# Start order, third-tile banks and SBUF map of an eight-core decoder layer

## The diff under test

At the start: the norm vectors are the first DMA on SyncE's queue, x chunk 0 the second; pieces 0 and 1 come as halves between x chunks 1, 2, 4 and 6, and ScalarE and VectorE split them by halves; piece 2 and the constants follow x. 14 matmuls on a zeroed tile run on TensorE before the first real one. Up tile 2 of the first FFN gets banks 4 and 5, so it has no bank in common with tiles 0 and 1; the sums of squares move from k == 2 to k == 6 of tile 1, and the spreading from tile 1 k == 4 to tile 2 k == 3. The T5 bias rows are computed after pieces 5 to 9 (before: 3 to 8). On GpSimd the bias tables wait for piece 4 and the copy of the rotation table stands ahead of the bias loads. The SBUF map: `dil_q`, `hid_pack`, `mla_qr` and the rotation's scratch lie over other buffers, the ring has 14 slots, and 16 later slots follow (6, 4, 4, and 2 over `bias`). The scratch for software DMA descriptors falls from 8192 to 4096.

```diff
-RAW, SPLIT, AHEAD = 11, 4, 3
+RAW, SPLIT, AHEAD = 14, 4, 3
-DMA_SCRATCH = 8192
-FIRST_AT = {0: 0, 3: 1, 6: 2}
+DMA_SCRATCH = 4096
+FIRST_AT = {1: (0, 0), 2: (0, 1), 4: (1, 0), 6: (1, 1)}
+WARM_UP = 14
-ACT_SLOTS, MLA_SLOTS, LOGIT_SLOTS = 3, 4, 3
-ACT_SLOTS_FROM, MLA_SLOTS_FROM, LOGIT_SLOTS_FROM = S["gates"] + 11, S["gates"] + 18, S["gates"] + 34
+ACT_SLOTS, MLA_SLOTS, LOGIT_SLOTS, BIAS_SLOTS = 6, 4, 4, 2
+ACT_SLOTS_FROM, MLA_SLOTS_FROM, LOGIT_SLOTS_FROM = S["gates"] + 14, S["gates"] + 24, S["gates"] + 39
+BIAS_SLOTS_FROM = LOGIT_SLOTS_FROM + LOGIT_SLOTS
...
+        def split_half_hi(act, s, half):
+            act.wait_ge(raw_loaded[s] if half else half_loaded[s], 16)
+            nc.scalar.activation(half_piece(w_hi, s, half), half_piece(raw_ring, s, half), ACT.Copy).then_inc(
+                hi_ready if half else first_hi, 1)
+        def split_half_lo(dve, s, half):
+            dve.wait_ge(hi_ready if half else first_hi, s + 1)
+            nc.vector.tensor_tensor(half_piece(w_lo, s, half), half_piece(raw_ring, s, half), half_piece(w_hi, s, half).bitcast(F32),
+                                    ALU.subtract).then_inc(lo_ready if half else first_lo, 1)
+        def up_banks(u):
+            return 4 if u == 2 else 2 * ((u + (u > 2)) % 2)
...
         @block.sync
+            sp.dma_start(gains[:, :], gains_in).then_inc(gains_loaded, 16)
             for k in range(KM):
                 if k in FIRST_AT:
-                    load(FIRST_AT[k])
+                    s, half = FIRST_AT[k]
+                    name, at, _ = SOURCE[s]
+                    sp.dma_start(half_piece(raw_ring, s, half),
+                                 weights[name][at, :, half * (PIECE // 2):(half + 1) * (PIECE // 2)]).then_inc(
+                        raw_loaded[s] if half else half_loaded[s], 16)
                 sp.dma_start(x[:, k, :], x_t[k]).then_inc(x_loaded[k], 16)
+            load(2)
             sp.dma_start(const[:, :], tables).then_inc(const_loaded, 16)
+            load(3)
+            load(4)
...
         @block.gpsimd
-            pool.wait_ge(x_loaded[KM - 2], 16)
+            pool.wait_ge(raw_loaded[4], 16)
...
         up_tile(a, j):
-                gate, up = bank[2 * (u % 2)][:, :], bank[2 * (u % 2) + 1][:, :]
-                if u >= 2:
-                    pe.wait_ge(up_taken, u - 1)
+                gate, up = bank[up_banks(u)][:, :], bank[up_banks(u) + 1][:, :]
+                if u >= 3:
+                    pe.wait_ge(up_taken, max(u - 1, 1) - (u < 5))
...
-                        if u == 1 and k == 2:
+                        if u == 1 and k == 6:
                             pe.wait_ge(const_loaded, 16)
                             pe.wait_ge(sumsq_added, KM)
                             token_sums(7, 0, (sumsq,)).then_inc(norm_full, 1)
-                        if u == 1 and k == 4:
+                        if u == 2 and k == 3:
                             spread(1, 6, first_columns)
...
+            pe.wait_ge(warm_ready, 1)
+            for n in range(WARM_UP):
+                nc.tensor.matmul(bank[7][:, 0:P], work[:, 3, 0:P], work[:, 3, 0:P], start=True, stop=True, skip_group_check=True)
...
         @block.scalar
-            act.dma_start(gains[:, :], gains_in).then_inc(gains_loaded, 16)
-            act.wait_ge(gains_loaded, 16)
             for k in range(KM):
-                if k in FIRST_AT:
-                    split_hi(act, FIRST_AT[k])
+                if k == 0:
+                    act.wait_ge(gains_loaded, 16)
                 act.wait_ge(x_loaded[k], 16)
                 round_chunk(k, G_FFN1)
+                if k % 2 == 0:
+                    split_half_hi(act, k // 4, k // 2 % 2)
+            split_hi(act, 2)
...
-ROW_PART_AFTER = {3 + n: n for n in range(len(ROW_PARTS))}
+ROW_PARTS = ROW_PARTS[2:] + ROW_PARTS[:2]
+ROW_PART_AFTER = {5: (0,), 6: (1,), 7: (2,), 8: (3,), 9: (4, 5)}
```

More of the change, by code:

```diff
@@ L158, in _lay_out_slots @@
     fresh = {s: s for s in range(RAW)}
-    for first, slots in ((ACT_SLOTS_FROM, ACT_SLOTS), (MLA_SLOTS_FROM, MLA_SLOTS), (LOGIT_SLOTS_FROM, LOGIT_SLOTS)):
+    for first, slots in ((ACT_SLOTS_FROM, ACT_SLOTS), (MLA_SLOTS_FROM, MLA_SLOTS), (LOGIT_SLOTS_FROM, LOGIT_SLOTS),
+                         (BIAS_SLOTS_FROM, BIAS_SLOTS)):
         fresh.update({first + n: len(fresh) + n for n in range(slots)})
@@ L321, in decoder_layer @@
         mix_mla = sb("mix_mla", [P, PAIRS, P], F32R)
+        turns = shared("turns", [P, SEQ])
+        position_i = shared("position_i", [P, SEQ], I32)
+        give_back()
+        raw_bias = shared("raw_bias", [P, BIAS_SLOTS, PIECE])
+        give_back()
         bias = sb("bias", [P, PAIRS * KEYS])
@@ L335, in decoder_layer @@
         lq = sb("lq", [P, KQ, OWN])
-        dil_q = sb("dil_q", [P, GROUPS, PAIRS, P])
         own_pack = sb("own_pack", [P, KM, P], F32R)
@@ L340, in decoder_layer @@
         w_lo = sb("w_lo", [P, SPLIT, PIECE], F32R)
-        turns = dil_q[:, 0, :, :].rearrange("p a n -> p (a n)")
-        position_i = dil_q[:, 1, :, :].rearrange("p a n -> p (a n)").bitcast(I32)
         stage = work
@@ L373, in decoder_layer @@
         mix_dil = shared("mix_dil", [P, PAIRS, P], F32R)
-        hid_pack = shared("hid_pack", [P, KF, P], F32R)
         raw_act = shared("raw_act", [P, ACT_SLOTS, PIECE])
-        shared("pad_act", [P, 2 * KM * SEQ - 2 * KM * OWN - PAIRS * P - KF * P - ACT_SLOTS * PIECE])
+        shared("pad_act", [P, 2 * KM * SEQ - 2 * KM * OWN - PAIRS * P - ACT_SLOTS * PIECE])
         mla_k = shared("mla_k", [P, PAIRS, SEQ])
@@ L386, in decoder_layer @@
         mla_q = shared("mla_q", [P, PAIRS, P])
-        mla_qr = shared("mla_qr", [P, PAIRS, P])
+        dil_q = shared("dil_q", [P, GROUPS, PAIRS, P])
         give_back()
@@ L391, in decoder_layer @@
         probs_t = shared("probs_t", [P, 2, KEY_BLOCKS * P])
+        mla_qr = shared("mla_qr", [P, PAIRS, P])
         give_back()
@@ L396, in decoder_layer @@
         raw_mla = shared("raw_mla", [P, MLA_SLOTS, PIECE])
-        merged_pack = shared("merged_pack", [P, KM, P], F32R)
         ffn_pack = shared("ffn_pack", [P, KM, P], F32R)
-        merged = shared("merged", [P, KM, OWN])
-        gated = shared("gated", [P, 2, KM, OWN])
         x2 = shared("x2", [P, KM, OWN])
@@ L403, in decoder_layer @@
         square2 = shared("square2", [P, KM, P])
+        merged_pack = shared("merged_pack", [P, KM, P], F32R)
+        merged = shared("merged", [P, KM, OWN])
+        gated = shared("gated", [P, 2, KM, OWN])
+        give_back()
+        shared("before_hid_pack", [P, 3 * KM * SEQ + MLA_SLOTS * PIECE + 2 * KM * P + 2 * KM * OWN])
+        hid_pack = shared("hid_pack", [P, KF, P], F32R)
         give_back()
@@ L415, in decoder_layer @@
         mix_columns, first_columns, ckv_columns = (columns[:, a:a + BLOCKS] for a in (0, BLOCKS + 2, 2 * BLOCKS + 2))
-        raw_loaded = [sem(f"raw_loaded{i}") for i in range(RAW + ACT_SLOTS + MLA_SLOTS + LOGIT_SLOTS)]
+        raw_loaded = [sem(f"raw_loaded{i}") for i in range(RAW + ACT_SLOTS + MLA_SLOTS + LOGIT_SLOTS + BIAS_SLOTS)]
+        half_loaded = [sem("half_loaded0"), sem("half_loaded1")]
+        first_hi, first_lo, warm_ready = sem("first_hi"), sem("first_lo"), sem("warm_ready")
         hi_ready, lo_ready, piece_done = sem("hi_ready"), sem("lo_ready"), sem("piece_done")
@@ L465, in raw, with half_piece @@
             slots = [raw_ring[:, n, :] for n in range(RAW)]
-            for tensor, count in ((raw_act, ACT_SLOTS), (raw_mla, MLA_SLOTS), (raw_logits, LOGIT_SLOTS)):
+            for tensor, count in ((raw_act, ACT_SLOTS), (raw_mla, MLA_SLOTS), (raw_logits, LOGIT_SLOTS), (raw_bias, BIAS_SLOTS)):
                 slots += [tensor[:, n, :] for n in range(count)]
             return slots[SLOT[s]][:, 0:WIDTH[s]]
+        def half_piece(tensor, s, half):
+            return tensor[:, s, half * (PIECE // 2):(half + 1) * (PIECE // 2)]
+        def split_half_hi(act, s, half):
[6 more added lines that the diff above has]
+                                    ALU.subtract).then_inc(lo_ready if half else first_lo, 1)
         def split_hi(act, s):
@@ L546, in load @@
                 sp.dma_start(raw(s), weights[name][at, :, column:column + WIDTH[s]]).then_inc(raw_loaded[SLOT[s]], 16)
+            sp.dma_start(gains[:, :], gains_in).then_inc(gains_loaded, 16)
             for k in range(KM):
                 if k in FIRST_AT:
-                    load(FIRST_AT[k])
+                    s, half = FIRST_AT[k]
[3 more added lines that the diff above has]
+                        raw_loaded[s] if half else half_loaded[s], 16)
                 sp.dma_start(x[:, k, :], x_t[k]).then_inc(x_loaded[k], 16)
+            load(2)
             sp.dma_start(const[:, :], tables).then_inc(const_loaded, 16)
-            sp.dma_start(position_i, positions.to_broadcast([P, SEQ])).then_inc(position_loaded, 16)
-            for s in range(len(FIRST_AT), S["end"]):
+            load(3)
+            load(4)
```

(36 more changed lines are left out.)

## The computation

```python
x = x + 0.5 * swiglu(rms_norm(x, ffn1_norm), ffn1_w_gate, ffn1_w_up, ffn1_w_down)      # D_FF = 2816
h = rms_norm(x, mix_norm)
c_q, c_kv, k_rope, q_d, k_d, v_d, g_a, g_b = split(h @ w_in)
y_a = MLA(c_q, c_kv, k_rope) @ w_br_mla               # 8 heads, causal
y_b = dilated_mixture(q_d, k_d, v_d, rel_bias) @ w_br_dil   # 3 groups of 8 heads, T5 bias
x = x + (sigmoid(g_a + b_a) * y_a + sigmoid(g_b + b_b) * y_b) @ w_out
x = x + 0.5 * swiglu(rms_norm(x, ffn2_norm), ffn2_w_gate, ffn2_w_up, ffn2_w_down)
return rms_norm(x, norm_final)
```

## Baseline

| | |
|---|---|
| time, median of 3 runs | 670.81 us (668.21 to 684.73) |
| profiled execution, its own time | 670.3 us |
| span of the profiled core (slowest; the others 660.5 to 665.9) | 668.2 us |
| PE busy (TensorE matmul) | 639.7 us, 96% |
| DVE busy (VectorE) | 394.2 us, 59% |
| ACT busy (ScalarE) | 311.9 us, 47% |
| DMA moved | 117.05 MB, mean 175 GB/s |
| granted TensorE clock, mean of the core | 0.983 |

### Its profile

One profiled execution on the slowest core, in us unless ns is written; L12 is line 12 of the kernel. 1 busy time (PEld: TensorE's weight loads), 2 busy tenths in 40 slices (PEclk: granted clock), 3 DMA queues, 4 the chain that ended last, 5 costly groups with the idle time before them and its releaser, 6 DMA issues.

```text
span 668.2 us, 7581 instructions; the slowest of 8 cores (660.5 to 668.2 us)
## 1 busy us (share of the span) xinstructions
PE 639.7 (96%) x2936; PEld 516.6 (77%) x2936; DVE 394.2 (59%) x517; ACT 311.9 (47%) x416; POOL 25.0 (4%) x50
## 2 busy tenths in 40 slices
PE   4899999799999999999999999999999998899995
PEld 3777788687888888888888888888878876677873
DVE  3655554244323345444435456877685889889986
ACT  5632233122122233332233435766554777698874
POOL 0100104200000000000001110000000000000000
PEclk9999999799999999999999999999999999799998
DMA  8982299423443232222233433999552999999991
GB/s 238 281 287 89 53 89 147 90 63 107 135 149 127 94 95 75 69 64 73 79 117 95 144 116 124 291 302 305 172 185 83 313 335 324 332 315 332 336 324 61
DMA packets 35603, 117.05 MB, mean 175 GB/s; under 512 B 4872, under 2 KB 5256, under 8 KB 35568
## 3 DMA queue, kind: packets, MB, share of 16 engines
q1 hardware_dynamic: 33696, 113.49, 54.2%
q0 software_dynamic: 1728, 3.05, 4.4%
q10 hardware_dynamic: 144, 0.03, 0.1%
HBM read 115.32 MB, written 1.23 MB: 174 GB/s over the span
## 4 chain that ended last, share of the span: by engine, by line
PE 79%; DMA 9%; DVE 3%; issue 3%; ACT 2%; POOL 2%; SPq 1%; DVEq 0%; ACTq 0%
PE bank L661 27%; PE bank L718 6%; PE bank L719 6%; PE bank L696 6%; PE bank L697 6%; PE bank L698 6%; PE bank L770 3%; DMA skew<-t_row 3%; DMA raw_ring<-in_down 3%; DMA raw_ring<-in_ffn_up 3%; PE bank L716 2%; PE bank L708 2%; PE bank L709 2%; PE bank L710 2%; POOL bias L585 2%
## 5 line engine op out<-in xcount | busy, mean ns | idle before, releaser
L487 DVE TENSOR_TENSOR w_lo<-raw_ring,w_hi 128x1024 fp32r<-128x1024 f32 (+2 forms) x174 | 198.9, 1159 | 216.5 <-ACT w_hi L479 215.3
L479 ACT ACTIVATE w_hi<-raw_ring 128x1024 fp32r<-128x1024 f32 (+2 forms) x174 | 171.9, 1002 | 193.1 <-PE bank L661 78.9
L661 PE MATMUL bank<-act_hi,w_hi 128*128 128x512 f32 x352 | 111.9, 400 | 9.3 <-ACT act_hi L1064 9.3
L661 PE MATMUL bank<-act_lo,w_hi 128*128 128x512 f32 x352 | 110.6, 396 | 0.0
L661 PE MATMUL bank<-act_hi,w_lo 128*128 128x512 f32 x352 | 110.2, 395 | 0.0
L661 PEld LDWEIGHTS bank<-act_hi,w_hi 128*128 128x128 f32 x352 | 66.9, 193 | 25.9 <-issue 12.4
L661 PEld LDWEIGHTS bank<-act_lo,w_hi 128*128 128x128 f32 x352 | 67.5, 192 | 14.4 <-DVE act_lo L1349 0.2
L661 PEld LDWEIGHTS bank<-act_hi,w_lo 128*128 128x128 f32 x352 | 67.4, 192 | 14.4
L696 PE MATMUL bank<-hid_hi,w_hi 128*128 128x512 f32 x176 | 68.6, 390 | 1.0 <-DVE hid_lo L1409 1.0
L697 PE MATMUL bank<-hid_lo,w_hi 128*128 128x512 f32 x176 | 68.5, 389 | 0.0
L698 PE MATMUL bank<-hid_hi,w_lo 128*128 128x512 f32 x176 | 68.5, 389 | 0.0
(11 more groups left out here) (241 smaller groups left out, 845.6 us busy)
## 6 DMA issues: line engine op xcount, KB each, us to landing
raw_ring<-in_ffn_up SPq DMA_DIRECT2D x44, 512.0 KB, 4.2
raw_ring<-in_up SPq DMA_DIRECT2D x24, 512.0 KB, 11.6
raw_ring<-in_gates SPq DMA_DIRECT2D x13, 512.0 KB, 5.4
raw_ring<-in_ffn_down SPq DMA_DIRECT2D x16, 384.0 KB, 3.1
raw_ring<-in_k SPq DMA_DIRECT2D x12, 512.0 KB, 5.5
raw_ring<-in_v SPq DMA_DIRECT2D x12, 512.0 KB, 5.2
raw_ring<-in_dq SPq DMA_DIRECT2D x12, 512.0 KB, 6.7
raw_ring<-in_down SPq DMA_DIRECT2D x11, 512.0 KB, 19.6
```

The source lines that it names most:

```text
L479: nc.scalar.activation(w_hi[:, n % SPLIT, 0:WIDTH[s]], raw(s), ACT.Copy).then_inc(hi_ready, 1)
L487: nc.vector.tensor_tensor(w_lo[:, n % SPLIT, 0:WIDTH[s]], raw(s), w_hi[:, n % SPLIT, 0:WIDTH[s]].bitcast(F32), ALU.subtract).then_inc(lo_r ...
L661: last = nc.tensor.matmul(out, w[:, SPLITS[s] % SPLIT, tile * P:(tile + 1) * P], moving[:, k, :], start=k == 0 and w is w_hi and moving is ...
```

## A guess before measuring

TensorE, busy for 96% of the span, was taken to bound the kernel. The front's 7.5 us and 1 us from the last pieces gave 8.5 us off some 670 us: 661.5 us, within 655 to 667.5.

## Timing with the edit

New time over old: 0.9843, so faster.

| | before | changed |
|---|---|---|
| time, median | 669.51 us (4 runs, 666.66 to 684.73) | 657.54 us (4 runs, 656.27 to 675.2) |
| ratio | | 0.9843, 95% interval 0.9812 to 0.9874 |
| spans of the eight cores in the profile | 660.5 to 668.2 us, mean 664.0 | 652.3 to 654.3 us, mean 653.6 |
| profiled execution, its own time | 670.3 us | 656.27 us |

The kernel became 1.6% faster, about 10.5 us; the mean span of the cores fell by 10.4 us. In some executions the cores of one die or of both are disturbed, show a lower granted clock and take some per cent longer; the medians and ranges in this table contain them, while the ratios, the run times told further down and the means over cores leave them out.

A forecast was written before the change was run, and what follows sets the result against it.

The forecast's parts named there:

- The moved copy: Rotation table copy on GpSimd, moved ahead of the bias loads: claimed to lie off the path, given no gain.
- The wait for the norm's columns and the slow products behind it: Tile 1: tile 2 in its own banks fills TensorE's wait, worth 2.1 us and about 2 us of slow running.
- An earlier start: First matmul, waiting until 9.28 us: norm vectors and chunk 0 first, half a piece behind, start it 1.5 us earlier.
- The 14 products on zeros: From 10 to 15 us: matmuls on zeros take over the slow stretch after the idle start, returning 9 matmuls or 1.9 us.
- The last pieces: At the end: last pieces come late, 2.5 us of ScalarE's waiting, of which 1 us is given to TensorE.
- The way to a slower kernel: Late x chunks, late tiles 3 and 4: gaps with slow stretches, 5 us apiece, 674 us; slower by over 2% 0.04.

## Afterwards

### Why the prediction was right in its size, and where its steps failed

The prediction gave 661.5 us, within 655 to 667.5, most likely a gain below 2%. Measured were 657.54 us, ratio 0.9843 (0.9812 to 0.9874), about 10.5 us for the 8.5 forecast. The direction, the size and two of the places were right. But of the 8.5 us, 3.4 were put where nothing was gained, and the largest single cause was dismissed: the copy of the rotation table on GpSimd, which the change moves ahead of the bias loads. Moved alone it makes the kernel before 3.9 us faster. The 3.4 us too much and the 3.9 us too little nearly cancel, so that the sum came within 2 us of the measured gain is in part luck.

**The moved copy was said to lie off the path. This step failed.** TensorE needs the core's own columns of the rotation table (`trig_own`) after up tile 8, at about 120 us, and in the kernel before GpSimd copied them only behind 16 bias loads, whose issue stood still for 10.89 us on the slowest core. TensorE waited 3.8 us there (2.0 us in the mean of the eight cores) and on that core ran six pairs of products at half rate behind it, 0.85 us apart instead of 0.45 us, with a granted clock of 0.50. With this one edit made to the kernel before, it took 664.6 us, ratio 0.9941 (0.9923 to 0.996), 3.9 us of the 10.5. With this one edit taken out of the whole change the ratio rose from 0.9843 to 0.9961, 7.9 us, because the copy then also swallows what the first 35 us gain: TensorE reaches the first down projection at 145.63 us in the mean of six cores, and at 145.59 us in the kernel before. This is the main cause of the outcome, in both directions. The wait list of TensorE beyond the first 70 us showed it; the prediction looked only at the two ends.

**The wait for the norm's columns and the slow products behind it, 4.1 us: right.** In tile 1 TensorE stood still for the norm's columns, and the change gives it tile 2, in banks of its own, to work on meanwhile. The 2.07 us of the prediction were one core's; in the mean of the eight TensorE waited 2.1 us for the columns and 0.9 us for the sums of squares ahead of them. With tile 2's banks and the places of sums and spreading put back alone, TensorE waits 2.7 us for the sums in the mean and runs slowly after it; the first down projection comes 4.5 us later and the end 4.8 us in the mean of the cores, 4.1 and 5.6 us in the time of two runs. The mechanism was as told, only that of the two waits (sums, columns) it is the first that comes back.

**An earlier start, 1.5 us: failed.** The first real product starts at 8.20 us in the mean of the cores, for 8.01 us before. The 9.28 us of the prediction were the latest core's, taken for all: the cores lay between 6.8 and 9.3 us before and lie between 7.6 and 8.8 us now. With whole pieces and the old order of transfers put back at the start the ratio is 0.9828 (0.9804 to 0.9852) from two runs, no different.

**The 14 products on zeros, 1.9 us: failed, although on six of the eight cores they do what they were meant to.** There the first real pairs start about 0.5 us apart (0.85 us without), while on cores 0 and 3 four pairs still run at half rate. But without them the ratio is 0.9819 (0.9797 to 0.984) and the down projection starts at 137.90 us for 137.91. Up to 28 us TensorE follows the arriving weight pieces and their splits; a faster TensorE waits longer for them, 1.7 us behind its first real product in the mean of the cores, for 0.9 us without the zeros. Slow running counts only where TensorE is the one that others wait for. The step took a count of products per 5 us as time lost, without asking what TensorE would meet when it got ahead. The Trainium skill, TensorE: Matmul & The Clock Gate, Part 1, says that the array's clock is halved by default and that activity releases it; the trace of the kernel before agrees behind the wait for the copy, where the granted clock reads 0.50 from 125 to 130 us with pairs 0.85 us apart. At the start of that kernel the pairs are as far apart, but the row of granted clock reads 1.00 from 10 to 15 us, so there the clock's part is not shown.

**The last pieces, 1 us: the mechanism right, the size too small.** With the slots of before put back alone the kernel took 660.48 us, ratio 0.9885 (0.9854 to 0.9917), so the slots brought 2.8 us (0.4%, with intervals of about 0.3% on either ratio); the stretch from the output projection to the end takes 102.69 us for 105.41, and 105.19 us with the slots of before put back. The first up weights of the second FFN go out 33.6 us ahead of that projection instead of 21.7 us, on core 3, and ScalarE's waits for the last weights are gone there (5.5 us in all with the slots of before). The 1 us was a guess of what part of ScalarE's wait of 2.5 us reaches TensorE; the waits of TensorE's weight loads for `w_lo` come to 3.6 us in the mean of the cores with the slots of before and to 1.2 us with the new ones.

**The way to a slower kernel** that was feared, gaps of TensorE at the start and in tiles 3 and 4 of 5 us apiece with their slow stretches, did not come: the gaps behind the first real product are 1.3 us at most, no slow stretch follows them, and none lies in tiles 3 and 4.

So about 4 us come from the copy, 3.4 us more from the front once the copy is out of the way (the first down product at 141.26 us with the copy moved alone, 137.91 with all), and 2.7 us from the slots. As neither the start nor the zeros gained anything, the 3.4 us are put down to tile 2. Not tried alone: the halved scratch for descriptors and the bias rows' new places. Nor was it tried whether the start's two parts would gain something together with a faster way through the splits.

### What to carry to other kernels

Before calling a moved instruction off the path, ask the trace who waits for what it writes, over the whole run: a copy of 0.4 us behind a queue of DMA issues held TensorE for 3.8 us and then for 2.4 us more of slow products, and with it in its old place the gain made ahead of it did not come through. A slow clock or a late start costs only where TensorE sets the pace; the sign is an engine that arrives early at the next wait. And a fixed point in time, such as a copy that comes when its queue allows, turns every saving ahead of it into a longer wait: remove it first.

### What the runs showed of the hardware

- GpSimd's DMA issues come in bursts with long standing between them, 12 issues in 7.9 us and then 6.35 to 10.89 us of standing with a descriptor scratch of 8192 (the kernel before and the one with only the copy moved, eight cores each); 6 issues in 4.0 us and then 4.2 to 6.8 us with 4096 (the changed kernel, and with the copy put back). The copy behind them on GpSimd waited as long.
- After idle stretches of 3.78 us (core 0 of the kernel before) and 2.97 us (core 0 with tile 2 put back) TensorE starts pairs of 512-column products 0.85 us apart instead of 0.45 us, for six and four pairs; the granted clock is 0.50 from 125 to 130 us behind the first. After 1.32 us (core 5 of the changed kernel) it does not.
- The changed kernel has 14 products on zeros of 128x128 (28 records) from 1.06 us on. On core 5 they last 5.00 us, 2.55 us of idling follow, and the first real pairs run at the fast rate; on core 3 they last 5.32 us, 2.08 us follow, and four pairs run at half rate. So in this one execution the shorter idle stretch had the slow products.
- The cores came closer together: spans of 652.3 to 654.3 us for 660.5 to 668.2. With the copy moved alone they were 656.1 to 662.3 us.
